# Dealing a prompt's expert rows anew between the projection and the attention of another sequence

### Which function is being tuned?

```python
def retrieve(hc):                                    # hc: 128 rows of 1024
    ...
    idx = i1 * N_KEYS + i2                           # (128, 8, 16) experts
    gate = jax.nn.softmax(best_s, axis=-1)
    u = expert_down[idx]
    act = jax.nn.gelu(jnp.einsum('thkd,td->thk', u, hc), approximate=False)
    wgt = (gate * act).astype(hc.dtype)
    return jnp.einsum('thk,thkd->td', wgt, expert_up[idx])

def _encoder_layer(x, c, ...):
    h = x * (1 + sc1) + sh1
    x = _layer_norm(DN_ALPHA * x + (1 + gt1) * _token_mixer(h, ...), ln1_g, ln1_b)
    h = x * (1 + sc2) + sh2
    return _layer_norm(DN_ALPHA * x + (1 + gt2) * _peer(h, w_query, sub_keys, expert_down, expert_up), ln2_g, ln2_b)
```

### What does the change do?

The prompt's rows are dealt anew. A projected tile takes 12 rows of each kind instead of 8, an attention tile 2 x 10 instead of 2 x 12. `SIDE_ORDER` and `DEAL` follow. The rings of the projection stay at 4 and 4; those of the attention become 5 and 5. The slots in the space of the projection's weights are laid out again, and with them the parts of the query weights that are loaded early (4 of 8 chunks in place of 5) and late.

```diff
--- before.py
+++ after.py
@@ -212,7 +212,7 @@
 
 
 
-PROJ_CHUNK, ATT_CHUNK = 8, 12
+PROJ_CHUNK, ATT_CHUNK = 12, 10
 assert 4 * PROJ_CHUNK + 8 * ATT_CHUNK == PH * TOPK
 
 
@@ -333,7 +333,7 @@
     tile0, tiles = SEQS[seq]
     side = seq == 1
     ORDER = (0, 1, 3, 4, 2)
-    SIDE_ORDER = ("d0 d1 d2 d3", "u0 u1 d4 d5", "u2 u3 d6 u4 d7 u5 u6 u7")
+    SIDE_ORDER = ("d0 d1 d2 d3 d4", "u0 u1 d5 u2 d6 d7", "u3 d8 u4 u5 d9 u6 u7 d10 u8 u9 d11 u10 u11")
     WIDTH = (512, 512, 512, 512, 256)
     with ExitStack() as ctx:
         def sb(name, shape, dt=F32):
@@ -427,9 +427,9 @@
                         rows.take_up(pool, chain, *before)
                     for what in " ".join(SIDE_ORDER).split():
                         if what[0] == "d":
-                            rows.gather_down(pool, io, b, i, int(what[1]))
+                            rows.gather_down(pool, io, b, i, int(what[1:]))
                         elif more:
-                            rows.gather_up(pool, io, *before, int(what[1]))
+                            rows.gather_up(pool, io, *before, int(what[1:]))
                     chain.close()
                 pairs(pool, emit)
                 rows.take_up(pool, chain, 1, tiles // 2 - 1)
@@ -500,9 +500,9 @@
 
                     for what in order.split() if side else ():
                         if what[0] == "d":
-                            rows.dot_row(dve, b, i, int(what[1]))
+                            rows.dot_row(dve, b, i, int(what[1:]))
                         elif more:
-                            rows.add_row(dve, *before, int(what[1]))
+                            rows.add_row(dve, *before, int(what[1:]))
 
                 before = (1 - b, i if b else i - 1)
                 side_rows(SIDE_ORDER[0])
@@ -606,7 +606,7 @@
     S = tiles * P
     KT = S // P
     side = seq == 1
-    DOWN, UP = 8, 4
+    DOWN, UP = 5, 5
     PAIRS = SEQS[1][1] // 2
     CONSTS = 48
     M_AT, TURN_AT, MIX_AT, READ_AT, LN_AT, H2_AT = 2, 3, ((4, 5), (6, 7)), (6, 8), 9, 12
@@ -638,9 +638,9 @@
         if side:
 
             free = keep["w_in_a"][:].rearrange("p c n -> p (c n)").rearrange("p (s d) -> p s d", d=D)
-            down, up = free[:, 0:DOWN, :], free[:, DOWN:DOWN + UP, :]
-            h2_p = [free[:, DOWN + UP + t, :] for t in range(2)]
-            x_in, heads_raw = free[:, DOWN + UP + 2, :], free[:, DOWN + UP + 3, :]
+            down, h2_p = free[:, 0:DOWN, :], [free[:, DOWN + t, :] for t in range(2)]
+            up, x_in, heads_raw = free[:, 14 - UP:14, :], free[:, 14, :], free[:, 15, :]
+            assert DOWN + 2 <= 8 <= 14 - UP
             earlier = 2 * PAIRS * PROJ_CHUNK
             side_rows = SideRows(nc, keep, sb, ATT_CHUNK, PAIRS * PROJ_CHUNK, (earlier + 4, earlier + 4, 2 * PAIRS),
                                  down, up, h2_p, DOWN, UP)
@@ -702,7 +702,7 @@
                     body(i, False, False)
             body(tiles - 1, False, True)
 
-        DEAL = (1, 1, 1, 1, 2, 2, 2, 2), (1, 1, 1, 2, 1, 2, 2, 2)
+        DEAL = (1, 0, 1, 1, 1, 2, 2, 2), (1, 1, 1, 1, 1, 2, 1, 2)
         assert all(sum(d) == ATT_CHUNK for d in DEAL)
 
         def rows_of(h):
@@ -788,9 +788,7 @@
                 w_query = io["w_query"].rearrange("(c p) n -> p c n", p=P)
                 sp.wait_ge(side_rows.dotted, side_rows.dotted_done + DOWN + side_rows.row(0, tiles, 0))
                 sp.wait_ge(stored, 48 * tiles)
-                for lo, hi in ((0, 4), (6, 7)):
-                    sp.dma_start(keep["w_in_a"][:, lo:hi, :], w_query[:, lo:hi, :]).then_inc(
-                        keep["w_query_loaded"], 16)
+                sp.dma_start(keep["w_in_a"][:, 0:4, :], w_query[:, 0:4, :]).then_inc(keep["w_query_loaded"], 16)
 
         if side:
             @block.gpsimd
@@ -1102,14 +1100,14 @@
                 for k in range(lo, hi) if side else ():
                     side_rows.add_row(dve, 1, last, k)
 
-            add_rows(0, 8)
+            add_rows(0, ATT_CHUNK - 4)
             if not side:
                 dve.wait_ge(rt.const_in, 16)
                 pick_pair(0)
             for c in range(2):
                 read_mix(last, c)
             residual(last)
-            add_rows(8, 10)
+            add_rows(ATT_CHUNK - 4, ATT_CHUNK - 2)
             if not side:
                 pick_pair(2)
             layer_norm(last)
@@ -1117,7 +1115,7 @@
                 for m in range(4, UNITS, 2):
                     pick_pair(m)
                     chain.close()
-            add_rows(10, ATT_CHUNK)
+            add_rows(ATT_CHUNK - 2, ATT_CHUNK)
             if side:
                 side_rows.finish(dve, chain, tiles)
             chain.close()
@@ -1506,7 +1504,7 @@
         def _(sp):
 
             w_query = io["w_query"].rearrange("(c p) n -> p c n", p=P)
-            late = ((4, 6), (7, 8))
+            late = ((4, 8),)
             for lo, hi in late:
                 sp.dma_start(keep["w_in_a"][:, lo:hi, 0:rt.QW], w_query[:, lo:hi, 0:rt.QW]).then_inc(
                     keep["w_query_loaded"], 16)
@@ -1710,7 +1708,7 @@
         @block.tensor
         def _(pe):
             pe.wait_ge(rt.const_in, 32)
-            pe.wait_ge(keep["w_query_loaded"], 16 * 6)
+            pe.wait_ge(keep["w_query_loaded"], 16 * 4)
 
             def up_row(n, s):
                 r = n * TOPK + s
@@ -1726,7 +1724,7 @@
                 mm.then_inc(upped, 1)
 
             rt.query(pe, 0, 0, 1)
-            pe.wait_ge(w_query_rest, 32)
+            pe.wait_ge(w_query_rest, 16)
             for m in range(1, AHEAD):
                 rt.query(pe, m, m, 1)
             for n in range(UNITS):
```

### What did one profiled run look like?

One profiled execution on the slowest core, in us unless ns is written; L12 is line 12 of the kernel. 1 busy time (PEld: TensorE's weight loads), 2 busy tenths in 40 slices (PEclk: granted clock), 3 DMA queues, 4 the chain that ended last, 5 costly groups with the idle time before them and its releaser, 6 DMA issues. The chain is left out here.

```text
span 4184.3 us, 36685 instructions
## 1 busy us (share of the span) xinstructions
PE 3326.7 (80%) x10454; PEld 1687.8 (40%) x10454; DVE 3043.2 (73%) x7036; ACT 799.6 (19%) x1604; POOL 2620.3 (63%) x2612
## 2 busy tenths in 40 slices
PE   7675995667776738888888888888888888888887
PEld 3453553445554423333333333333333333333333
DVE  1368676899999877777777777777777777777774
ACT  0331111455555411111111010101011111101100
POOL 0000465655666537777777777777777777777775
PEclk9887997888998869999999999999999999999999
DMA  9503798988888879999999999999999999999997
GB/s 359 207 36 131 246 313 311 347 295 294 310 321 323 300 268 411 420 420 418 418 413 415 419 410 416 415 412 417 414 413 416 415 418 409 419 409 418 414 410 315
DMA packets 429646, 1499.27 MB, mean 358 GB/s; under 512 B 47200, under 2 KB 67760, under 8 KB 427184
## 3 DMA queue, kind: packets, MB, share of 16 engines
q0 software_dynamic: 368640, 1342.34, 81.3%
q1 hardware_dynamic: 45432, 127.50, 8.0%
q10 hardware_dynamic: 15416, 27.58, 1.8%
HBM read 1463.91 MB, written 33.33 MB: 358 GB/s over the span
## 5 line engine op out<-in xcount | busy, mean ns | idle before, releaser
L1722 PE MATMUL e_acc<-e_up,e_diag 128*128 128x512 f32 x4096 | 1961.5, 625 | 320.2 <-DMA e_up<-in_up,e_idx 216.3
L1625 DVE CUSTOM_DVE_ANT_0 e_down<-e_down,e_h_ps 128x1024 f32<-128x1024 f32 x1024 | 1244.7, 1220 | 659.9 <-DMA e_down<-in_down,e_idx 657.6
L1722 PEld LDWEIGHTS e_acc<-e_up,e_diag 128*128 128x128 f32 x4096 | 767.4, 197 | 1473.3 <-issue 823.2
L1552 POOL DMA_INDIRECT e_down<-in_down,e_idx x1024 | 990.4, 967 | 369.0 <-issue 259.9
L1552 POOL DMA_INDIRECT e_up<-in_up,e_idx x1024 | 999.5, 976 | 337.3 <-issue 269.4
L280 POOL DMA_INDIRECT w_in_a<-in_up,a_idx_up x192 | 243.8, 1270 | 222.4 <-DVE sums L311 180.2
L575 PE MATMUL p_acc<-w_in_a,p_h1t 128*128 128x512 f32 x640 | 283.0, 601 | 42.8 <-DVEq L493 42.7
L1355 ACT ACTIVATE e_gate_e<-e_best,e_neg_b 128x16 f32<-128x16 f32 x64 | 19.7, 307 | 1458.0 <-DVEq L1408 1458.0
L1158 PE MATMUL a_turn<-ident_sb,a_prob 128*128 128x128 f32 x784 | 137.0, 312 | 176.0 <-ACT a_prob_t L835 147.8
L311 DVE SCALAR_TENSOR_TENSOR sums<-w_in_a,a_wgt,sums 128x1024 f32<-128x1024 f32 x192 | 246.8, 1285 | 21.1 <-DMA w_in_a<-in_up,a_idx_up 12.0
L272 POOL DMA_INDIRECT w_in_a<-in_down,a_idx_down x192 | 212.2, 1105 | 76.3 <-issue 54.4
(11 more groups left out here) (216 smaller groups left out, 3336.9 us busy)
## 6 DMA issues: line engine op xcount, KB each, us to landing
wm<-in_w_mod SPq DMA_DIRECT2D x6, 4096.0 KB, 22.1
w_in_a<-in_w_in SPq DMA_DIRECT2D x4, 4096.0 KB, 19.3
e_down<-in_down,e_idx POOLq DMA_INDIRECT x1024, 9.8
e_up<-in_up,e_idx POOLq DMA_INDIRECT x1024, 9.8
w_in_a<-in_w_query SPq DMA_DIRECT2D x1, 8192.0 KB, 26.7
scratch_qt<-p_qk_t ACTq DMA_DIRECT2D x10, 512.0 KB, 3.2
a_q_t<-scratch_qt SPq DMA_DIRECT2D x20, 256.0 KB, 6.6
scratch_h<-a_merged ACTq DMA_DIRECT2D x10, 512.0 KB, 7.7
```

What stands on the lines that cost most here:

```text
L1552: pool.indirect_dma_start(ring, None, table, bass.IndirectOffsetOnAxis(ap=index, axis=0)).then_inc(landed, 16)
L1625: nc.vector.tensor_tensor_reduce(row, row, h2_ps[:], 1.0, 0.0, ALU.mult, ALU.add, dots[n % 2][:, s:s + 1]).then_inc(dotted, 1)
L1722: mm = nc.tensor.matmul(acc[t % 2][:, c * 512:(c + 1) * 512], diag[n % 2][:, s, :], up[:, r % RING, c * 512:(c + 1) * 512], start=n % PH = ...
```

### How fast was the old version?

| | us |
|---|---|
| median of 3 runs | 4185.85 (4185.75 to 4188.23) |
| the profiled execution | 4186.09 |
| its span in the profile | 4184.3 |
| VectorE busy | 3043.2 |
| TensorE busy | 3326.7 |
| GpSimd busy | 2620.3 |

### What was predicted before the run?

The prediction took VectorE to bound the sample's attention and TensorE the projection. Its terms, -76 - 3 + 49 + 6 = -24 us, gave 4162 us, with a range of 4135 to 4190 us.

### What happened to the run time?

The kernel now needs 0.87% more time.

The changed kernel takes 4224.64 us (4219.25 to 4226.18, 4 runs) against 4187.04 us (4185.75 to 4191.4, 4 runs) on the same chip: 1.0087 times as long, 95% interval 1.0075 to 1.0098. It is 37.6 us slower, where 24 us less were forecast.

A forecast was written before the change was run, and what follows sets the result against it.

The forecast's parts named there:

- 49 us in its tiles: Projection: seven tiles, the first having no adds, each 7 us longer at 39 us a tile, 49 us more.
- 6 in its tail: Add tail behind the last projected tile: it grows by four gathers, 6 us more.
- VectorE's work was put at 33 us a tile: Projection: VectorE's work goes from about 23 to 33 us a tile, just over TensorE's 32.
- GpSimd's 8 us of waiting a tile: Projection: 8 more gathers need 12 us; the tile takes 36 us if all this waiting is filled, 44 if none.
- its way to a slower time: Projection's rings of four keep their waits: tile 45 us, stage 91 + 6 us longer, about 4204 us; slower by over 0.2%: 0.14.
- the attention's term: Sample's attention: 32 rows of each kind leave, 80 us less VectorE work, of which 95%, 76 us, is counted as gained.
- 3 us at its end: Attention's last chunk: two adds fewer, some 3 us less.
- the chain of the heads: Attention: new waits in the head-to-head chain through ScalarE and TensorE, the reason for counting 76 of 80 us.
- the experts' start would cost nothing: Start of the experts: the changed split of the query weights was put at nothing.

### Why was the prediction wrong?

The main cause of the slower time is the projection's rings of four slots. Given rings of eight (the down ring in the space of the output weights, which the sample's attention then lacks) and nothing else, the changed kernel took 4174.15 us instead of 4224.64: the whole loss of 37.6 us and 13 us more. With twelve rows of each kind a projected tile holds 35.1 us of VectorE's work, and VectorE, not TensorE's 32.4 us, sets the pace. It could not keep that pace: a slot freed by a dot came back 6 us later (in one tile a dot frees its slot at about 625.4 us, and the dot that uses the slot again starts at 631.41), and three other slots hold only some 4 us of dots. So VectorE stood 5.9 us a tile waiting for gathers that GpSimd could not issue for want of a slot, and a tile took 42.6 us. With eight slots those waits fell to 0.2 us a tile and the tile to 36.5. The ring's wait was there before the change: VectorE's 32.4 us of a tile then held 25.1 of work and 4.9 of waiting for gathers, hidden behind TensorE, so there was little free time to put rows into. The Trainium skill's page "Perfetto Trace Analysis", section "Optimization Strategy", says that the same gap coming back on the engine that should be full can mean too few buffers for the next tile; the trace agrees, with 23.5 us of such gaps in four tiles at four slots and 0.8 at eight.

- *That the moved rows would cost the projection 49 us in its tiles and 6 in its tail.* The stage grew by 76.9 us, 8.6 of them in the tail. Two terms were mis-sized. VectorE's work was put at 33 us a tile, from a stretch that held part of the first tile, which has no adds; four tiles with both hold 25.1 us before the change and 35.1 after. And GpSimd's 8 us of waiting a tile were taken to be more than half fillable. They were waits for slots, so more rows through the same ring could not fill them: GpSimd still waited 6.1 us a tile for VectorE (5.6 before), and VectorE 5.9 for the gathers. The forecast had named this as its way to a slower time, with 45 us a tile and 4204 us in all, and gave a slower time a chance of 0.14; the measured time lies beyond that too, because the attention's term failed as well.
- *That the attention would give back 95% of VectorE's work that left it, 76 us, and 3 us at its end.* It gave back 43.5. The step from "VectorE is busy 92% of the stretch" to "the stretch falls by VectorE's work" failed: the chain of the heads, for which the forecast took off 4 us of 80, took more than 30. Right behind VectorE stood the chain of each pair of heads: scores on TensorE, mask on VectorE, exponentials on ScalarE, transposes on TensorE, and the next pair of scores only when both masks are done (the order is the kernel's; the traces show each of these engines waiting for the one ahead of it). With the rows' dots and adds cut to an eighth of their columns, which takes 37 of VectorE's 76 us a tile, an attention tile still took 84.9 us; it takes 92.6 before the change and 87.1 after. So with the rows dealt this way about 7.7 us a tile, 62 us in eight tiles, were there to be gained, by one run. Of what the chain leaves, some depends on the heads behind which the rows stand: with one row moved from head 6 to head 1 and one from head 8 to head 11 the kernel took 4215.05 us, 9.6 less. With those two rows taken from heads 2 and 9 instead it took 4227.52, because the time came back as waits for the norms' roots. The end gave nothing either: from the root of the last tile to the first gather of the experts it took 71.3 us before and 73.3 after, since VectorE, with two adds fewer, waited 10.6 us for the output projection on TensorE instead of 3.7.
- *That the down ring of 5 in the attention would not matter.* The forecast gave it no term, and the trace shows that it needed none: waits for gathers do not appear among VectorE's waits in the changed kernel's attention.
- *That the experts' start would cost nothing.* The experts took 3.1 us longer with the new split of the query weights. All five kernels with the new split took 2672.9 to 2673.7 us there, the kernel before 2670.1 in its one trace. TensorE waited 1.0 us in all for late query weights in the changed kernel and 0.3 us with rings of eight, which took as long, so this wait is not the whole of it; the cause stays open.

The sum as measured: +2.8 before the projection, +76.9, -43.5, +3.1, that is +39 us of span.

### What carries over to other kernels?

Before moving side work into a stage with slack, add the moved work to the engine that does it, over tiles that hold all of it, and then look at the ring that feeds it: a wait for a free slot is not slack to be filled, and slots times the work per slot must cover the time from freeing a slot to its next data. Where an engine at 92% is the limit, ask what the next chain takes without its work, since a stage falls only to that; here cutting the side work to an eighth of its columns showed it in one run.

### What did the runs show of the hardware?

TensorE's time for the same matmuls grew when it began to wait for others (25.2 us in four projected tiles of the changed kernel, all of it for VectorE). Over four projected tiles it was busy 129.76 us at a granted clock of 1.00 before the change, 145.48 us at 0.92 in the changed kernel, and 136.32 us at 0.98 with rings of eight. A single matmul of 512 columns takes 592 ns in most cases and 1193 ns at most in the projections, which is the ratio of the two levels, 2.4 and 1.2 GHz. The Trainium skill's page "TensorE: Matmul & The Clock Gate", Part 1, says that a gate passes only some of the clock's pulses unless TensorE is kept busy; the trace agrees, with 1.00 in the stretch without gaps and 0.92 in the one with them. How much of a tile's 42.6 us the lower clock made, apart from VectorE's waits, was not tried by itself.
